# First norm's squares summed by token while the first two products run side by side, and the last product by token halves with the samples stored as 64 short rows

## What was changed

**First norm.** The squares are no longer made from `xT` by tile and added by GpSimd. ScalarE squares `x_tok` by token block and has the instruction sum along the row (`token_squares`, 128x1024, one column of `ss_col` each): blocks 0 to 2 as soon as they land, the samples and block 3 after the last `h_hi`. Five fp32 transposes of a broadcast column put the sums where `norm_sum` had put them. GpSimd has no `add_squares(0)`.

**Start.** TensorE turns x by token block as it lands: seven of the eight channel tiles have a bank of their own, the parameters come after the second block, the samples after the third, tile 7 last. Of the copies to `xT` ScalarE takes tiles 1 and 3. VectorE makes `w_lo` of blocks 0 and 1 before any `h_lo`; ScalarE makes `w_hi` of block 1 after the second `h_hi`.

**First two products.** They run side by side, one input tile at a time, in the order high by high, low weights by high, and at the end, behind the transposes for the norm, high weights by low activations (`first_two`).

**Last product.** All 18 matmuls of the first token half come before the 18 of the second (`product_by_halves`), with a signal between; VectorE adds the half, squares it and adds the squares itself (`add_last`), so GpSimd and ScalarE make no squares of the last tile.

**End.** TensorE turns tiles of blocks 0 and 1 while the last adds run. The samples are laid out as 64 rows (sample, tile) of 128 and turned in one transpose, and their sums are made for the same 64 rows. One logarithm and one exponential serve all. The y blocks have four pairs of banks; ScalarE and VectorE share them, blocks 2 and 3 by halves of 512 channels; SP stores the samples first, then y0, y1 and four halves.

```diff
             "pe": ["par", "xs"] + [f"x{m}" for m in range(KD)],
-            "dve": ["par", "wconv", "xs"] + [f"x{m}" for m in range(KD)],
+            "dve": ["par", "wconv", "xs", "x0", "x2", "x4", "x5", "x6", "x7"],
+            "act": ["ss0", "ss1", "ss2", "x1", "x3", "ss_s", "ss3"],
...
+        def x_bank(m):
+            return acc[:, m] if m < 4 else aux[:, m - 4]
...
+            sp.wait_ge(fin["act"].sem, fin["act"].at("ys"))
+            sp.dma_start(o["y_sample"].rearrange("b t (m p) -> (b t m) p", p=P), y_tok[0:KD * NS, QB, 0:P]).then_inc(y_stored, 16)
+            store("dve", "y0", 0, whole)
+            store("act", "y1", 1, whole)
+            store("act", "y2_low", 2, low)
+            store("dve", "y2_high", 2, high)
+            store("act", "y3_high", 3, high)
+            store("dve", "y3_low", 3, low)
...
+            def product_by_halves(n, slot, kt, xh, xl):
+                pe.wait_ge(acc_read, n - 1)
+                pe.wait_ge(w_hi_made, n + 1)
+                pe.wait_ge(w_lo_made, n + 1)
+                for b in range(2):
+                    for part, (w, x) in enumerate(((w_hi, xh), (w_hi, xl), (w_lo, xh))):
+                        for k in range(kt):
+                            last = nc.tensor.matmul(acc[:, 2 * slot + b, 0:TH], w[:, slot, k * P:(k + 1) * P],
+                                                    x[:, k, b * TH:(b + 1) * TH], start=part == 0 and k == 0,
+                                                    stop=part == 2 and k == kt - 1)
+                    if b == 0:
+                        fin["pe"].done("half", last)
+                last.then_inc(acc_full, 1)
...
+            for b in range(QB):
+                pe.wait_ge(x_in[b], 16)
+                for m in range(KD - 1):
+                    tr = turn_x(b, m)
...
+            first_two(0, 0, [0, 1])
+            first_two(0, 1, [0, 1])
+            for k in (2, 3):
+                for n in range(2):
+                    first_two(0, n, [k])
+            for n in range(2):
+                first_two(1, n, range(4))
+            for k in range(4, KD):
+                for n in range(2):
+                    first_two(0, n, [k])
+            for n in range(2):
+                first_two(1, n, range(4, KD))
+            pe.wait_ge(up["act"].sem, up["act"].all())
+            pe.wait_ge(up["dve"].sem, up["dve"].all())
+            for b in range(QB):
+                nc.tensor.transpose(aux[:, 0, b * P:(b + 1) * P], ss_col[:, b:b + 1].to_broadcast([P, P]), ident)
+            nc.tensor.transpose(aux[:, 1, 0:NS], ss_col[0:NS, QB:QB + 1].to_broadcast([NS, P]), ident[0:NS, 0:NS]).then_inc(ss_full, 1)
+            for n in range(2):
+                first_two(2, n, range(KD))
...
+            pe.wait_ge(fd.sem, fd.at("ss_a"))
+            token_sums(range(2))
+            pe.wait_ge(rstd_made, 4)
+            pe.wait_ge(y_fin_made, KD - 1)
+            turn_y(0, range(KD - 1))
+            turn_y(1, range(4))
+            pe.wait_ge(fd.sem, fd.at("ss_b"))
+            token_sums(range(2, QB))
+            pe.wait_ge(fd.sem, fd.at("ss_s"))
+            Z.done("sums", nc.tensor.matmul(acc[:, 2, 2 * QB:2 * QB + 2], s_tok[:, 0], ones[:, 0:2], start=True, stop=True))
+            pe.wait_ge(fd.sem, fd.at("y_s"))
+            Z.done("ys", nc.tensor.transpose(acc[0:KD * NS, 2, P:2 * P], s_tok[:, 1, 0:KD * NS], ident))
+            Z.done("y0", turn_y(0, [KD - 1]))
...
+            for b in range(3):
+                token_squares(f"ss{b}", b, x_in[b], x_tok[:, b], P, f"ss{b - 1}" if b else None)
+            for m in (1, 3):
+                act.wait_ge(upe.sem, upe.at(f"x{m}"))
+                U.done(f"x{m}", nc.scalar.activation(xT[:, m, 0:SEQ], x_bank(m), ACT.Copy))
             convert(0, 0, 0)
...
             for m in range(KD):
-                norm_tile(0, m, m % 2, up["dve"].sem, up["dve"].at(f"x{m}"))
-            convert(N_IN_A + 1, 1, 0)
-            norm_factor(0)
+                norm_tile(0, m, m % 2, *x_kept(m))
+                if m == 1:
+                    convert(N_IN_A + 1, 1, 0)
+            token_squares("ss_s", QB, xs_in, xs_tok[0:NS, :], NS, "ss2")
+            token_squares("ss3", 3, x_in[3], x_tok[:, 3], P, "ss_s")
...
             convert(0, 0)
+            convert(N_IN_A + 1, 1)
             for m in range(KD):
                 norm_tile(0, m)
-            convert(N_IN_A + 1, 1)
...
-            add_squares(0)
+            pool.wait_ge(up["act"].sem, up["act"].all())
             pool.dma_start(cnt[:], a["pool_table"].rearrange("p (g t) -> p g t", g=4)).then_inc(pool_in, 16)
```

More of the change, by code:

```diff
@@ L218, in build @@
             par_rows = sb("par_rows", [2, P], F32, s)
+            ss_col = sb("ss_col", QB + 1, F32, s)
         with ExitStack() as s:
@@ L773, in _, with turn_x @@
             U = up["pe"]
+            def turn_x(b, m):
+                return nc.tensor.transpose(x_bank(m)[:, b * P:(b + 1) * P], x_tok[:, b, m * P:(m + 1) * P], ident)
             pe.wait_ge(const_in, 16)
[L775 to L780, removed]
@@ new lines, in _, with first_two @@
+            pe.wait_ge(up["dve"].sem, up["dve"].at("xs"))
+            for b in range(QB):
+                tr = turn_x(b, KD - 1)
+            U.done(f"x{KD - 1}", tr)
+            def first_two(part, n, tiles):
+                w, x, ready = ((w_hi, h_hi, h_hi_made), (w_lo, h_hi, h_hi_made), (w_hi, h_lo, h_lo_made))[part]
+                if part == 0 and tiles[0] == 0:
+                    pe.wait_ge(*x_kept(2 * n))
+                    pe.wait_ge(*x_kept(2 * n + 1))
+                pe.wait_ge(w_lo_made if part == 1 else w_hi_made, n + 1)
+                for k in tiles:
+                    pe.wait_ge(ready, k + 1)
+                    for b in range(2):
+                        last = nc.tensor.matmul(acc[:, 2 * n + b, 0:TH], w[:, n, k * P:(k + 1) * P], x[:, k, b * TH:(b + 1) * TH],
+                                                start=part == 0 and k == 0, stop=part == 2 and k == KD - 1)
+                if part == 2:
+                    last.then_inc(acc_full, 1)
@@ L841, in _ @@
             for n in range(N_V):
-                product(N_IN_A + n, n % 2, KD, h_hi, h_lo, **(normed(0) if n == 0 else {}))
-                if n == 0:
-                    norm_sum(0)
+                if n >= 2:
+                    product(N_IN_A + n, n % 2, KD, h_hi, h_lo)
                 if n == 2:
@@ L1454, in _ @@
             Z, fd, fa = fin["pe"], fin["dve"], fin["act"]
-            banks = [acc[:, 0:2], acc[:, 2:4], aux[:, 0:2], acc[:, 0:2], acc[:, 2:4]]
-            pe.wait_ge(y_fin_made, KD)
-            pe.wait_ge(acc_read, N_ALL)
[L1458 to L1472, removed]
+            banks = [aux[:, 0:2], aux[:, 2:4], acc[:, 0:2], acc[:, 2:4]]
@@ new lines, in turn_y, with token_sums @@
+            def turn_y(b, tiles):
+                for m in tiles:
+                    tr = nc.tensor.transpose(banks[b][:, m // 4, (m % 4) * P:(m % 4 + 1) * P], y_fin[:, m, b * P:(b + 1) * P], ident)
+                return tr
+            def token_sums(chunks):
+                for c in chunks:
+                    mm = nc.tensor.matmul(acc[:, 2, 2 * c:2 * c + 2], ssum[:, c * P:(c + 1) * P], ones[:, 0:2], start=True, stop=True)
+                return mm
+            pe.wait_ge(fd.sem, fd.at("ss_a"))
@@ L2555, in add_squares, with add @@
             def add_squares(k):
-                if k:
-                    pool.wait_ge(ss_full, k)
+                pool.wait_ge(ss_full, k)
                 nc.gpsimd.memset(ssum[:], 0.0).then_inc(ss_clear, 1)
-                pool.wait_ge(ss_clear, k + 1)
-                def add(i):
-                    for s in range(2):
-                        before = KD * k + 2 * i + s
+                pool.wait_ge(ss_clear, k)
+                def add(i, slots=2):
+                    for s in range(slots):
+                        before = KD * (k - 1) + 2 * i + s
                         pool.wait_ge(sq_made, before + 1)
-                        if k or s or not isinstance(i, int):
+                        if k > 1 or s or not isinstance(i, int) or i:
                             pool.wait_ge(ss_added, before)
```

153 lines of the change are left out of this document (103 added, 50 removed).

## The program it belongs to

```
def _rmsnorm(x, g):
    y = x * rsqrt(mean(x * x, axis=-1) + 1e-6)
    return y * g

xp, xs = x_prompt (1, 512, 1024), x_sample (8, 1, 1024)
# layer 0: x += W_out [ dilated attention || pooling ] ( W_in RMSNorm(x) );  x += SwiGLU(RMSNorm(x))
# layer 1: x += gated DeltaNet(RMSNorm(x));                                   x += SwiGLU(RMSNorm(x))
...
y = RMSNorm(x)        # the final norm, for prompt and samples
```

## Baseline

| what | value |
|---|---|
| median of 3 runs | 1481.2 us (1480.39 to 1481.99) |
| the profiled execution, own time | 1481.44 us |
| its span | 1479.6 us |
| PE busy | 1427.6 us (96%) |
| DVE busy | 801.4 us (54%) |
| ACT busy | 575.1 us (39%) |
| POOL busy | 201.2 us (14%) |

### One profiled run, no edit

One profiled execution on the slowest core, in us unless ns is written; L12 is line 12 of the kernel. 1 busy time (PEld: TensorE's weight loads), 2 busy tenths in 40 slices (PEclk: granted clock), 3 DMA queues, 4 the chain that ended last, 5 costly groups with the idle time before them and its releaser, 6 DMA issues.

```text
span 1479.6 us, 29631 instructions
## 1 busy us (share of the span) xinstructions
PE 1427.6 (96%) x11476; PEld 1384.7 (94%) x11476; DVE 801.4 (54%) x1323; ACT 575.1 (39%) x1001; POOL 201.2 (14%) x192
## 2 busy tenths in 40 slices
PE   6999999999999999998999998999999999999997
PEld 5997889999999999997988888899999999999997
DVE  5576545444344334577777878766644434443442
ACT  4223324322122222457666666665442212221233
POOL 5600003200000000112232222230310000000002
PEclk8999999999999999999999999999999999999999
DMA  5563224654455323322122222133422333232322
GB/s 177 133 160 86 55 70 129 207 174 124 146 180 171 100 85 96 88 59 58 46 61 74 75 58 70 34 89 86 116 86 86 99 94 91 85 100 85 94 84 79
DMA packets 241360, 147.48 MB, mean 100 GB/s; under 512 B 5884, under 2 KB 238865, under 8 KB 240868
## 3 DMA queue, kind: packets, MB, share of 16 engines
q1 hardware_dynamic: 239376, 140.61, 32.8%
q0 software_dynamic: 1584, 5.70, 1.2%
q10 hardware_dynamic: 332, 0.24, 0.1%
HBM read 137.35 MB, written 26.36 MB: 111 GB/s over the span
## 4 chain that ended last, share of the span: by engine, by line
PE 88%; DVE 8%; issue 2%; DMA 1%; ACT 1%; SPq 0%; DVEq 0%; ACTq 0%
PE acc L742 60%; PE acc L1061 9%; DVE y L2262 2%; PE acc L874 1%; PE aux L923 1%; PE aux L1178 1%; PE aux L1206 1%; PE aux L951 1%; PE aux L1215 1%; PE aux L1183 1%; DVE h_lo L1899 1%; DVE w_lo L1891 1%; PE acc L893 1%; PE acc L1118 1%; PE acc L987 1%
## 5 line engine op out<-in xcount | busy, mean ns | idle before, releaser
L1482 ACT ACTIVATE w_hi<-w_raw 128x1024 fp32r<-128x1024 f32 (+1 forms) x200 | 207.2, 1036 | 268.5 <-PE acc L742 233.5
L1891 DVE TENSOR_TENSOR w_lo<-w_raw,w_hi 128x1024 fp32r<-128x1024 f32 (+1 forms) x200 | 253.1, 1266 | 103.5 <-ACT w_hi L1482 96.4
L742 PE MATMUL acc<-h_hi,w_hi 128*128 128x260 f32 x1600 | 210.8, 284 | 3.7 <-ACT h_hi L1494 2.9
L742 PE MATMUL acc<-h_lo,w_hi 128*128 128x260 f32 x1600 | 210.9, 284 | 1.8 <-DVE h_lo L1899 1.8
L742 PE MATMUL acc<-h_hi,w_lo 128*128 128x260 f32 x1600 | 209.0, 283 | 0.0
L742 PEld LDWEIGHTS acc<-h_hi,w_hi 128*128 128x128 f32 x1600 | 199.4, 188 | 4.8 <-ACT h_hi L1494 3.3
L742 PEld LDWEIGHTS acc<-h_lo,w_hi 128*128 128x128 f32 x1600 | 200.2, 189 | 2.9 <-DVE h_lo L1899 2.8
L742 PEld LDWEIGHTS acc<-h_hi,w_lo 128*128 128x128 f32 x1600 | 199.4, 189 | 0.0
L2567 POOL TENSOR_TENSOR ssum<-ssum,sq 128x520 f32<-128x520 f32 x40 | 61.5, 1539 | 807.2 <-issue 702.1
L1904 DVE TENSOR_TENSOR xT<-acc,xT 128x520 f32 (+1 forms) x64 | 44.8, 700 | 162.1 <-PE acc L742 160.9
L742 PE MATMUL acc<-g_hi,w_hi 128*128 128x260 f32 x896 | 121.2, 282 | 1.3 <-ACT w_hi L1482 1.3
(11 more groups left out here) (421 smaller groups left out, 1983.3 us busy)
## 6 DMA issues: line engine op xcount, KB each, us to landing
w_raw<-in_w_ffn_gate SPq DMA_DIRECT2D x44, 512.0 KB, 3.9
w_raw<-in_w_ffn_up SPq DMA_DIRECT2D x44, 512.0 KB, 3.8
w_raw<-in_w_ffn_down SPq DMA_DIRECT2D x32, 512.0 KB, 3.9
w_raw<-in_w_in_c SPq DMA_DIRECT2D x32, 512.0 KB, 4.2
w_raw<-in_w_in_a SPq DMA_DIRECT2D x16, 512.0 KB, 6.0
w_raw<-in_w_ffn_down SPq DMA_DIRECT2D x16, 384.0 KB, 3.4
w_raw<-in_w_out_a SPq DMA_DIRECT2D x8, 512.0 KB, 4.3
s_in<-in_state_gdn SPq DMA_DIRECT2D x8, 512.0 KB, 4.3
```

Of the source, the lines that this page charges most:

```text
L742: last = nc.tensor.matmul(acc[:, 2 * slot + b, 0:TH], w[:, slot, k * P:(k + 1) * P], x[:, k, b * TH:(b + 1) * TH], start=part == 0 and k == 0,
L1482: nc.scalar.activation(w_hi[:, slot, 0:kt * P], w_raw[:, slot, 0:kt * P], ACT.Copy).then_inc(w_hi_made, 1)
L1891: nc.vector.tensor_tensor(w_lo[:, slot, 0:kt * P], w_raw[:, slot, 0:kt * P], w_hi[:, slot, 0:kt * P].bitcast(F32), ALU.subtract).then_inc( ...
```

## Timing with the edit

| | before | after |
|---|---|---|
| median of 4 runs, us | 1480.8 (1479.32 to 1481.99) | 1463.94 (1462.51 to 1464.48) |
| profiled execution, own time / span, us | 1481.44 / 1479.6 | 1462.51 / 1460.7 |

What follows compares the result with a forecast made beforehand. TensorE is busy nearly throughout, so gains lie at both ends, where the chain leaves it: 1481.44 - 9.4 (start) - 5.5 (end) = 1466.5, or 1466.3 as median. Range: 1463.9 less 0.4 for run variation, to 1471.5.

Steps and rivals of the forecast that it cites:

- The mechanism of the start: First two products: without GpSimd's additions `h_lo` takes about 0.75 us and matmuls queue without holes; gain 9.4 us.
- rival 2: First norm: `h_lo` stays at 1.78 us because something other than GpSimd slows it; 1470.1 us in all, chance 7%.
- the first matmul that the forecast counts without a hole: First two products: from 16.9 us, when `w_hi` of block 1 is there, 92 matmuls remain, queued; pair ends at 30.5.
- Rival 1: First two products: the clock does not come back within the pair; start gains only 2.1, 1473.6 us in all, chance 11%.
- rivals 3 and 4: Projection: waits for something unmoved, start's gain lost, 1475.7 us, 7%; or clock stays at 1.2 GHz, up to 1489, 3%.
- as done at the lower level: Start: early transposes of x counted at the throttled clock, 0.22 us each; first tile complete at about 12.3.
- the price of that choice at 0.7: Start: with the recorded clock of 1.00 instead, transpose steps halve and everything behind comes about 0.7 us earlier.
- bound of 28.8: First two products: end of the pair at 28.8 us if the clock stays up, against 30.5 forecast.
- The end: After the last matmul: first y store at 4.15 instead of 9.65, writing still 5.4 us; gain 5.5 us.
- The price of the lost cover: First two products: `h_lo` staying at 1.78 us would end the pair at 34.3, leaving a start gain of 5.6; chance 7%.

Runs made afterwards that it cites:

- Squares alone: Kernel before with only the first norm's squares summed by token on ScalarE and no first-norm additions on GpSimd; 1474.71 us, ratio 0.9952.
- additions beside: Changed kernel with eight unused GpSimd additions of zeros put back beside the conversions, starting before `h_lo`; 1468.42 us, ratio 0.9908 to the kernel before.
- warm start: Changed kernel with nine matmuls on zeros before block 0 and idle transposes in two later TensorE waits; 1464.08 us, ratio 0.9892 to the kernel before.
- start alone: Kernel before with only the start of the change, the end left as it was; 1471.8 us, ratio 0.9940.
- Additions later: Changed kernel with eight unused GpSimd additions put back, started only once both `w_lo` are made; 1469.59 us, ratio 0.9917 to the kernel before.

## Looking back

### Why the prediction was right

**The mechanism of the start held.** `h_lo` at 0.75 (from 16.7 on, 18.7 in the forecast), no addition before the second norm, one stretch at 1.2 GHz of 3.4 us, TensorE not waiting for the factor: all as named. "Squares alone" and "additions beside" show that the additions, though on no chain, set `h_lo`; that excludes rival 2's cause. From the first matmul that the forecast counts without a hole to the third product it has 13.6 us (16.9 to 30.5); in the profile it is 13.6 (15.30 to 28.86). Rival 1 fell with the clock back at 19.2, rivals 3 and 4 with a middle that is no longer after the change than before it.

**The term that was mis-sized is the start: 9.4 forecast, 11.0 in the profile.** The step was to count every transpose of x "as done at the lower level", first tile complete at about 12.3, pair over at 30.5. In the profile of after the clock had risen by 8.9, 18 of the 32 transposes took 0.11, the first tile was complete at 10.8, `w_hi` of block 0 started at 11.93 and everything behind came 1.7 earlier. The prediction put the price of that choice at 0.7, which was too low. That the step was a choice for one of two executions and not a constant is shown by the second profile: clock low until 21, third product at 30.88, gain 9.0. Which of the two a profile catches is luck. The forecast's own bound of 28.8 for "the clock stays up" is undercut by "warm start", 27.25, because the transposes then gain as well.

**The end was right in size**: 5.5 forecast, 5.7 measured, and 11.4 to 11.5 in every profile with the whole of the new end and all its stores. One part of it was not named. In the old end TensorE stands idle for 2.1 us before it turns `y_fin`, and the earlier trace rows show 16 turns in 2.92. The chain of waits before, and the window of these 16 with its granted clock of 0.64:

```profile
1467.51 1.58 PE aux L1471 x8
```

```profile
1464.59:1467.51 2.92, 2.92 (x17) 2.92 (x18) 0.00 (x0) 1.25 (x1) 0.69 (x1) 0.64 0.00 0
```

In "squares alone", with the same old end, the clock is 1.00 there, and the chain of waits has the same 16 and the next 8 faster:

```profile
1462.14 1.97 PE acc L1477 x16
1464.10 0.87 PE aux L1477 x8
```

Before, these 24 took 2.92 + 1.58. So some 1.7 of the old 17.1 us was the clock falling after the pause, in the executions in which it fell: before and "start alone" (17.1 and 17.3), not "squares alone" (15.4). Against an old end of 15.4 the gain is 4.0. The new end has no such pause; its turns run at 1.00.

**The price of the lost cover was too high.** Rival 2 put slow `h_lo` at 3.8 us (34.3 for 30.5). "Additions later" and "additions beside" lost 1.3 and 1.8 in the pair. That few matmuls stand behind the last `h_lo` was in the rival's sum already (it has sixteen, the traces show 18). What it had too high is the pace: 1.71 us a step, read from before, where "additions later" has 1.38. Why an `h_lo` takes 1.55 beside these additions and took 1.78 beside those of before is not shown.

**The parts of the start** are worth what the others leave. Taken out of after one at a time they cost 1.3 to 1.8 (additions put back), 2.9 (side by side) and 2.9 (earlier start), less than the 11.0 together; in the old order the additions alone are worth 5.8.

**What adds up.** 11.0 or 9.0 at the start and 5.7 at the end are 14.7 to 16.7 us; the medians moved by 16.9 in the first series and 15.5 in the second. What remains is within the wandering of the middle. That the middle takes 1420 us in one profile and 1426 in another goes with where the clock is at 0.50, as said above the experiments; what decides in which execution it falls I have not found out.

### What to carry to other kernels

An engine that is on no chain can still set the pace of its neighbour: ask for the duration of the same instruction with and without it running. Put the operand that is made last into the matmuls that come last, and a slow maker costs less: here its end came 5.7 us later and the pair's 1.3. When only the ends are edited, compare stage times from the chain, and take a second profile of the same kernel before explaining a difference of 2 us.

### What the hardware showed that was not expected

- The start of the clock differs between executions of one kernel: in after its transposes turn fast at 8.9 us in one profile, and in the other no matmul is fast before 21. With nine matmuls on zeros ahead of the transposes it was 6.2, in the one profile taken; that they brought it about is not shown.
- In the middle, the clock falls to 0.50 for 3.4 or 6.8 us at a time, near 200 us and between 650 and 690 in some profiles and not in others. 3.4 us of it go with 1.5 to 1.8 us lost at the first place and some 1.1 at the second.
- GpSimd's additions and `h_lo` slow each other without one waiting for the whole of the other: 1.30 (the first line of after's end, above, almost alone) and 0.75 apart, 1.40 and 1.55 together in "additions later", where an addition starts every 1.47 (18.59, 20.06) and seven steps of `h_lo` take 9.5 us, 1.36 each. Both are less than 2.05, the sum of the two apart.
- Stores from 64 partitions run at about 198 GB/s where those from 128 run at 388.
